# The last expert item's rows are added on TensorE by one-hot products, and the other items' rows are loaded and summed beside its last pair

### Which function is being tuned?

```python
def _moe(h, router, wg, wu, wd):
    logits = jnp.einsum('bld,de->ble', h, router)
    top_v, top_i = lax.top_k(logits, TOP_K)
    gates = jax.nn.softmax(top_v, axis=-1)
    dense_gate = jnp.sum(jax.nn.one_hot(top_i, N_EXPERTS) * gates[..., None], axis=-2)
    out = jnp.zeros_like(h)
    for e in range(N_EXPERTS):
        out = out + dense_gate[..., e:e + 1] * _swiglu(h, wg[e], wu[e], wd[e])
    return out
...
        x = x + g2 * f          # g2: one vector for the prompt rows, one for the sample rows
```

### What was edited?

The scatter of the last item goes away. Its gated rows, multiplied on VectorE by each slot's own `g2` as well, are spread on TensorE by a one-hot matrix (`pick`, row of slot against row of output) and accumulated in the PSUM banks that hold `x`. For that `x` enters the banks as an accumulating product with the identity instead of a transpose; three of the six banks are filled ahead of the last item's last `down`, three behind it. The rows of the other items are asked for by GpSimd once the last item's weight rounding has come to its third piece from the end; they land in buffers outside the weight ring. VectorE sums groups 0 and 1 within the last pair, GpSimd sums group 2. Since rows of the last item are not in `y_rows`, `y_rows` is set to zero at the start of layer 0 by five DMAs (2.36 MB) that read the cleared `ktil`.

```diff
@@ -418,7 +418,9 @@
         aX = tiles(sb("aX", 2 * 256)[:, :], 2)
         h_tok = tiles(sb("h_tok", 3 * D)[:, :], 3)
         hg_tok = sb("hg_tok", D)
-        y_tok = tiles(xring[:, 0:6 * D], 6)
+        y_tok = [h_tok[:, 0], h_tok[:, 1], h_tok[:, 2], hT[:, 0:D], hT[:, D:2 * D], hg_tok[:, :]]
+        g2_slot = sb("g2_slot", D)[:, :]
+        in_sample, in_prompt = small[:, 56:57], small[:, 57:58]
         ysb = sb("ysb", D)
         g2_tok = tiles(sb("g2_tok", 2 * D)[:, :], 2)
         g2_sb = sb("g2_sb", 128)
@@ -561,15 +563,10 @@
                 with sp.Fori(0, PAIRS // 2) as q:
                     for r in range(2):
                         load_pair(r, (i, q, e * NFX))
-            sp.wait_ge(sem("scatter_done"), n_items + 1)
-            for g, (t0, n) in enumerate(TB):
-                for r in range(2):
-                    sp.dma_start(y_tok[0:n, 2 * g + r], y_rows[T * r + t0:T * r + t0 + n, :]
-                                 ).then_inc(sem("y_loaded%d" % g), 16)
             for g, (t0, n) in enumerate(TB):
                 sp.wait_ge(sem("y_ready"), g + 1)
                 out, r0 = (y_out[0], t0) if g < 2 else (y_out[1], 0)
-                sp.dma_start(out[r0:r0 + n, :], y_tok[0:n, 2 * g]).then_inc(sem("y_stored"), 16)
+                sp.dma_start(out[r0:r0 + n, :], y_tok[2 * g][0:n]).then_inc(sem("y_stored"), 16)
             sp.wait_ge(sem("y_stored"), 48)
 
 
@@ -1132,6 +1129,14 @@
                 gate_up(i, q, r, 1)
                 down(i, q, r - 1, first)
 
+            def old_rows(g, f):
+
+                t0, n = TB[g]
+                o = use(("x_tok", g, f))
+                for k in range(4):
+                    mm(o[0:n, 128 * k:128 * k + 128], xT[:, (4 * f + k) * T + t0:(4 * f + k) * T + t0 + n], ident,
+                       start=k == 0, stop=False, skip_group_check=True)
+
             def item(i, more):
 
                 pair(i, 0, 1, True)
@@ -1151,6 +1156,9 @@
                 turn(i, q, 1)
                 if more:
                     first_gate_up(i + 1, 1)
+                else:
+                    for g, f in ((2, 0), (2, 1), (0, 0)):
+                        old_rows(g, f)
                 down(i, q, 1)
 
             invert(0)
@@ -1161,13 +1169,15 @@
             with pe.Fori(0, last_item) as i:
                 item(i, True)
             item(last_item, False)
-            for g, (t0, n) in enumerate(TB):
-                for f in range(2):
-                    o = use(("x_tok", g, f))
-                    for k in range(4):
-                        last = nc.tensor.transpose(o[0:n, 128 * k:128 * k + 128],
-                                                   xT[:, (4 * f + k) * T + t0:(4 * f + k) * T + t0 + n], ident)
-                    full(last, ("x_tok", g, f))
+            for g, f in ((0, 1), (1, 0), (1, 1)):
+                old_rows(g, f)
+            pe.wait_ge(sem("spread_ready"), 1)
+            for f in range(2):
+                pe.wait_ge(sem("last_rows"), f + 1)
+                for g, (t0, n) in enumerate(TB):
+                    name = ("x_tok", g, f)
+                    full(mm(ps(name)[0:n, :], pick[:, g, 0:n], ysb[:, 512 * f:512 * f + 512], start=False, stop=True,
+                            skip_group_check=True), name)
 
 
         @block.scalar
@@ -1564,6 +1574,8 @@
                     round_piece(i + 1, 0, 1, 0)
                     silu(i + 1, 0, 0)
                     round_piece(i + 1, 0, 1, 1)
+                if not more:
+                    return
                 act.wait_ge(sem("down_done"), i * PAIRS + (PAIRS + 2))
                 act.wait_ge(sem("scatter_done"), i + 1)
                 act.wait_ge(sem("gate_ready"), i + 1)
@@ -2226,6 +2238,33 @@
                 piece_rest(i, q, r + 1, 0)
                 multiply(i, q, r)
 
+            def sum_rows(g):
+
+                n = TB[g][1]
+                dve.wait_ge(sem("y_loaded%d" % g), 32)
+                rows = y_tok[2 * g][0:n]
+                link(v.tensor_tensor(rows, rows, y_tok[2 * g + 1][0:n], ALU.add))
+                link(v.tensor_tensor(rows, rows, g2_tok[0:n, g // 2], ALU.mult))
+
+            def spread_last():
+
+                for g in range(3):
+                    last = v.tensor_scalar(pick[:, g, :], cst[:, CIO:CIO + 128], 128.0 * g, inv_sb[:, 0:1], ALU.add, ALU.is_equal)
+                last.then_inc(sem("spread_ready"), 1)
+                v.tensor_scalar(in_sample, inv_sb[:, 0:1], SEQ - 0.5, None, ALU.is_gt).then_inc(sem("sample_known"), 1)
+                v.tensor_scalar(in_prompt, inv_sb[:, 0:1], SEQ - 0.5, None, ALU.is_lt).then_inc(sem("sample_known"), 1)
+
+            def last_rows(i):
+
+                dve.wait_ge(sem("down_done"), i * PAIRS + (PAIRS + 2))
+                dve.wait_ge(sem("scatter_done"), i + 1)
+                dve.wait_ge(sem("gate_ready"), i + 1)
+                dve.wait_ge(sem("g2_slots"), 1)
+                for f in range(2):
+                    c = slice(512 * f, 512 * f + 512)
+                    v.scalar_tensor_tensor(ysb[:, c], banks[4 + f][:, :], gate_now[:, 0:1], g2_slot[:, c], ALU.mult, ALU.mult
+                                           ).then_inc(sem("last_rows"), 1)
+
             def item(i, more):
 
                 if more:
@@ -2234,6 +2273,8 @@
                 for r in range(2):
                     pair(i, 1, r)
                 take_gate(i)
+                if not more:
+                    spread_last()
                 if more:
                     dve.wait_ge(sem("put_at"), i + 1)
                     read_inverse(i + 1)
@@ -2249,6 +2290,8 @@
                     tokens_rest(i + 1, 0)
                     piece_rest(i + 1, 0, 0, 0)
                 multiply(i, q, 1)
+                if not more:
+                    sum_rows(0)
                 if more:
                     tokens_rest(i + 1, 1)
                     piece_rest(i + 1, 0, 0, 1)
@@ -2257,6 +2300,10 @@
                 if more:
                     piece_rest(i + 1, 0, 1, 0)
                     multiply(i + 1, 0, 0)
+                if not more:
+                    sum_rows(1)
+                    last_rows(i)
+                    return
                 dve.wait_ge(sem("down_done"), i * PAIRS + (PAIRS + 2))
                 dve.wait_ge(sem("gate_ready"), i + 1)
                 v.tensor_scalar(ysb[:, 512:1024], banks[5][:, :], gate_now[:, 0:1], None, ALU.mult
@@ -2275,18 +2322,16 @@
                 item(i, True)
             item(last_item, False)
 
-            for g, (t0, n) in enumerate(TB):
-                dve.wait_ge(sem("y_loaded%d" % g), 32)
-                first = y_tok[0:n, 2 * g]
-                link(v.tensor_tensor(first, first, y_tok[0:n, 2 * g + 1], ALU.add))
-                if g == 0:
-                    dve.wait_ge(sem("g2_loaded"), 32)
-                link(v.tensor_tensor(first, first, g2_tok[0:n, g // 2], ALU.mult))
-                for f in range(2):
-                    take(dve, ("x_tok", g, f))
-                    half = y_tok[0:n, 2 * g, 512 * f:512 * f + 512]
-                    last = v.tensor_tensor(half, half, ps(("x_tok", g, f))[0:n, :], ALU.add)
-                last.then_inc(sem("y_ready"), 1)
+            for f in range(2):
+                for g, (t0, n) in enumerate(TB):
+                    name = ("x_tok", g, f)
+                    take(dve, name)
+                    if g == 2:
+                        dve.wait_ge(sem("sample_summed"), 1)
+                    half = y_tok[2 * g][0:n, 512 * f:512 * f + 512]
+                    last = v.tensor_tensor(half, half, ps(name)[0:n, :], ALU.add)
+                    if f:
+                        last.then_inc(sem("y_ready"), 1)
 
 
         @block.gpsimd
@@ -2332,6 +2377,11 @@
                 pool.dma_start(s_smp[:, :].rearrange("p (h n) -> p h n", h=HEADS),
                                state_in[l].rearrange("h k v -> k h v")).then_inc(sem("state_loaded"), 16)
                 clear_tables(l)
+                if l == 0:
+                    for t0 in range(0, 2 * T, 128):
+                        n = min(128, 2 * T - t0)
+                        pool.dma_start(y_rows[t0:t0 + n, :], ktil[0:n, 0:D]).then_inc(sem("rows_cleared"), 16)
+                    pool.wait_ge(sem("rows_cleared"), 16 * ((2 * T + 127) // 128))
                 pool.wait_ge(sem("decays_ready"), l + 1)
                 for h in range(HEADS):
                     if h >= 2:
@@ -2387,7 +2437,25 @@
             with pool.Fori(0, last_item) as i:
                 get_rows(i + 1)
                 put_rows(i)
-            put_rows(last_item)
+            pool.wait_ge(sem("sample_known"), 2)
+            pool.wait_ge(sem("g2_loaded"), 32)
+            nc.gpsimd.tensor_scalar(y_tok[0], g2_tok[:, 1], in_sample, None, ALU.mult)
+            nc.gpsimd.tensor_scalar(g2_slot, g2_tok[:, 0], in_prompt, None, ALU.mult).then_inc(sem("g2_part"), 1)
+            pool.wait_ge(sem("g2_part"), 1)
+            nc.gpsimd.tensor_tensor(g2_slot, g2_slot, y_tok[0], ALU.add).then_inc(sem("g2_slots"), 1)
```

(13 more changed lines are left out.)

### What does the profiler show before the change?

One profiled execution on the slowest core, in us unless ns is written; L12 is line 12 of the kernel. 1 busy time (PEld: TensorE's weight loads), 2 busy tenths in 40 slices (PEclk: granted clock), 3 DMA queues, 4 the chain that ended last, 5 costly groups with the idle time before them and its releaser, 6 DMA issues.

```text
span 1809.4 us, 26839 instructions
## 1 busy us (share of the span) xinstructions
PE 1660.8 (92%) x9270; PEld 1376.1 (76%) x9270; DVE 1280.4 (71%) x1482; ACT 1063.8 (59%) x1295; POOL 113.5 (6%) x117
## 2 busy tenths in 40 slices
PE   6987888999989879849999999999999999999995
PEld 3775567999978745737888888888888888888884
DVE  3455555555445554457989889988898898898985
ACT  4353444444344434446777777777777777777772
POOL 1022010000000400000001000010010000100000
PEclk8998998999989989968999999999999999999998
DMA  9860452445436123158999999999999999999992
GB/s 387 309 246 1 181 198 99 163 162 194 148 120 251 70 105 131 55 213 291 391 359 384 381 355 391 374 357 389 366 380 381 355 391 375 357 383 372 378 374 106
DMA packets 111403, 494.16 MB, mean 273 GB/s; under 512 B 8048, under 2 KB 8352, under 8 KB 98928
## 3 DMA queue, kind: packets, MB, share of 16 engines
q1 hardware_dynamic: 107136, 479.60, 70.4%
q0 software_dynamic: 3840, 12.57, 1.9%
q10 hardware_dynamic: 368, 1.19, 0.2%
HBM read 484.97 MB, written 8.35 MB: 273 GB/s over the span
## 4 chain that ended last, share of the span: by engine, by line
PE 85%; DVE 7%; ACT 3%; issue 2%; DMA 2%; DVEq 0%; SPq 0%; ACTq 0%; POOLq 0%
PE bank L1124 17%; PE bank L1092 11%; PE bank L1093 11%; PE bank L1096 11%; PE bank L597 8%; PE bank L599 7%; PE bank L598 7%; PE bank L633 2%; PE bank L1109 1%; PE bank L605 1%; PE bank L769 1%; PE bank L778 1%; DVE wm_lo L1623 1%; ACT wm_hi L1217 1%; DVE w_lo L2200 1%
## 5 line engine op out<-in xcount | busy, mean ns | idle before, releaser
L2200 DVE TENSOR_TENSOR w_lo<-xring,w_hi 128x2048 fp32r<-128x2048 f32 x224 | 513.1, 2290 | 77.0 <-ACT w_hi L1514 65.1
L1514 ACT ACTIVATE w_hi<-xring 128x2048 fp32r<-128x2048 f32 x224 | 428.0, 1911 | 5.3 <-PE bank L1096 5.3
L1092 PE MATMUL bank<-w_hi,hg_hi 128*128 128x512 f32 x896 | 362.6, 405 | 0.6 <-DVE hg_lo L2205 0.6
L1093 PE MATMUL bank<-w_hi,hg_lo 128*128 128x512 f32 x896 | 350.5, 391 | 0.0
L2200 DVE TENSOR_TENSOR wd_lo<-xring,wd_hi 128x2048 fp32r<-128x2048 f32 x112 | 256.6, 2291 | 16.9 <-ACT wd_hi L1514 15.4
L1514 ACT ACTIVATE wd_hi<-xring 128x2048 fp32r<-128x2048 f32 x112 | 215.0, 1919 | 59.0 <-PE bank L1124 58.7
L1096 PE MATMUL bank<-w_lo,hg_hi 128*128 128x512 f32 x896 | 240.8, 391 | 0.0
L1096 PEld LDWEIGHTS bank<-w_lo,hg_hi 128*128 128x128 f32 x896 | 168.6, 188 | 35.5 <-DVE w_lo L2200 0.5
L1092 PEld LDWEIGHTS bank<-w_hi,hg_hi 128*128 128x128 f32 x896 | 168.8, 188 | 33.5 <-DVE hg_lo L2205 1.0
L1093 PEld LDWEIGHTS bank<-w_hi,hg_lo 128*128 128x128 f32 x896 | 169.3, 189 | 31.4
L597 PE MATMUL bank<-hm_hi,wm_hi 128*128 128x288 f32 x480 | 152.8, 318 | 29.0 <-DVE hm_lo L1660 11.0
(11 more groups left out here) (323 smaller groups left out, 2535.5 us busy)
## 6 DMA issues: line engine op xcount, KB each, us to landing
xring<-w_moe SPq DMA_DIRECT2D x336, 1024.0 KB, 6.4
ring<-w_ada SPq DMA_DIRECT2D x32, 1536.0 KB, 8.8
ring<-w_win SPq DMA_DIRECT2D x22, 1024.0 KB, 5.1
ring<-w_up SPq DMA_DIRECT2D x22, 1024.0 KB, 4.7
ring<-w_down SPq DMA_DIRECT2D x8, 1408.0 KB, 5.9
ring<-w_wo SPq DMA_DIRECT2D x8, 1024.0 KB, 5.2
ring<-w_wqb SPq DMA_DIRECT2D x2, 1152.0 KB, 5.5
ring<-w_wkvb SPq DMA_DIRECT2D x2, 1024.0 KB, 4.7
```

The lines of the kernel that those rows point to most:

```text
L1092: mm(banks[r % 2][:, :], hg_hi[:, k], part(w_hi, k), start=k == 0, stop=False)
L1093: mm(banks[r % 2][:, :], hg_lo[:, k], part(w_hi, k), start=False, stop=False)
L1514: A(w_hi[:, p] if p < 2 else wd_hi[:, r % 2], xpiece[:, r % 2, p], ACT.Copy).then_inc(sem("hi_done"), 1)
L2200: v.tensor_tensor(lo, xpiece[:, r % 2, p], hi.bitcast(F32), ALU.subtract).then_inc(sem("lo_done"), 1)
```

### How long did it take before?

| what | us |
| --- | --- |
| median of three runs | 1812.39 (1811.21 to 1813.22) |
| the profiled execution, and its span | 1811.24, 1809.4 |
| TensorE busy over the span | 1660.8 (92%) |
| last weight piece but two of the last item rounded on ScalarE (line 1514) | 1767.53, for 1.91 |
| the scatter of the last item's rows, in the chain that ended last | 1787.08, for 3.31 |
| the load of `y_rows`, in the same chain | 1791.80, for 7.44 |
| median from issue to landing: 512 KB of `g2` rows on GpSimd's queue | 8.0 |
| memset of `ktil`, then of `hT`, in layer 0 (GpSimd), and GpSimd's next work | 37.38, 47.55, 106.39 |

### What was expected?

A serial chain behind the last `down`, not an engine, was taken to set the end: span 1799.4 us against 1809.4, 10 us gained, less 0.5 us for clearing, net about 9.5; predicted 1802.9 us, range 1799.0 to 1807.5.

### What happened to the run time?

New time over old: 0.9966, so close to no change.

The changed kernel takes 1806.02 us (median of ten runs, 1804.3 to 1809.16) against 1812.65 us of the kernel before (ten runs, 1810.18 to 1813.65): ratio 0.9966, 95% interval 0.9956 to 0.9975. That is 6.6 us between the medians, where 9.5 us were forecast.

The account below looks back on a forecast made before the run.

Parts of the forecast that it names:

- The forecast chain: Around the last `down`: TensorE's products, one add and the store end the span near 1799.4 us against 1809.4, gaining 10.
- in the last pair, where it has idled: Last pair of the last item: VectorE sums groups 0 and 1 in idle time, with no time added for them.
- the clearing of `y_rows`: At layer 0: up to 2.36 MB, 6.6 us if the weight stream has no slack; 0.5 us was taken.
- The way to the other side: Late rows hold VectorE and the last `down`, eating the 10 us, plus 6.6 us clearing: about 1817 us; slower 0.03.

### Why was the prediction right in direction and range, and where its sum failed?

**What made the kernel faster.** The rows of the other items are loaded and summed beside the last pair and no longer behind the last scatter. From the last transposes of hidden values to the end the trace shows 28.46 us before and 20.15 us after. With the load and the sums put behind the last product again, and all else of the change kept, it was 28.92 us and the kernel took 1815.43 us, ratio to before 1.0028: without the early load and the early sums nothing is gained. GpSimd's operations slowed the sums there by some 2.7 us; without that this tail would be about 26.2 us, an estimate. Against 28.46 us before, that leaves some 2 us to the scatter's removal, and against 18.14 us, the tail in which GpSimd holds nobody, some 8 us to the load and the sums.

**The forecast chain held.** The prediction summed a tail that is TensorE alone: three banks of `x`, the last down, three more banks, six one-hot products, one add, the store; it gave 10 us of gain. With the gains of the slots left out and the sample rows' sums moved to VectorE, so that GpSimd computes nothing in the last item, the chain that ended last is just this, and the tail is 18.14 us, 10.32 us shorter than before.

**The step that failed: the arithmetic put on GpSimd was counted as free.** The prediction had VectorE sum groups 0 and 1 "in the last pair, where it has idled", so that these sums cost TensorE nothing, and GpSimd's operations do not stand in its sum at all. They slowed VectorE twice, which held TensorE:

- In the middle of the last item GpSimd lays out the `g2` of each slot. VectorE's rest of a weight piece took 4.50 us instead of 2.29 us, TensorE waited 1.81 us, and its clock fell from 2.4 to 1.2 GHz for most of 4 us. The stage grew from 108.03 to 111.74 us; with the three GpSimd operations left out it was 107.99 us. The fall of the clock is not certain: three traces have this wait, the clock fell in two of them (stages of 111.74 and 111.75 us), and in the third, of the kernel with the rows asked for behind the last down, it stayed at 1.00 and the stage was 110.07 us. So the wait costs about 2.0 us, and the clock 1.7 us more when it falls.
- In the last pair GpSimd sums the sample rows while VectorE sums group 0: 2.98 and 3.25 us instead of 1.23 us each, and the last down 1.76 us late. With the sample rows' sums on VectorE they took 1.22 us each and the tail fell from 20.15 to 18.20 us.

Both together are 3.7 + 2.0 = 5.7 us in the profiled execution of the changed kernel. This is shown by traces, one of each kernel, and not by the times. By the medians the changed kernel gained 6.6 us, and the kernel in which GpSimd computes nothing in the last item 7.0 us (by its interval 5.3 to 10.1 us), which is not clearly more and not clearly less than the 9.5 us of the forecast. How often the clock falls in the runs without a trace was not seen, so what makes up the 2.9 us between forecast and medians stays open in part.

**Where luck helped.** 1806.02 us lies in the stated range, 1799.0 to 1807.5 us. The two risks that the prediction named, rows that land late and the clearing of `y_rows`, cost nothing that can be seen; that a loss it did not name still fitted into the range is luck.

**How the two engines block each other.** In the last pair the lengths fit taking turns: GpSimd's first sum ran from 1783.19 to 1785.58 us and VectorE's, begun at 1783.68, ended at 1786.66, 1.08 us behind it; GpSimd's second, begun at 1785.66, ended at 1788.87 and VectorE's second at 1789.95, again 1.08 us behind. A VectorE operation with one operand in PSUM was not slowed: in layer 0 of the changed kernel one on 128x512 took 0.69 us at 144.79 us, among GpSimd's tensor_tensor operations (142.28 to 146.79 us), and 0.69 us at 154.44 us, with GpSimd idle. The Trainium skill says, on the page "SBUF — State Buffer", in "Who interferes with whom", that a VectorE instruction with two SBUF inputs contends with a GpSimd instruction that reads SBUF, and in the page's summary that the second to issue "fully blocks until the first finishes". The trace agrees for the tensor_tensor operations: GpSimd's ran from 1708.45 to 1711.03 us, and VectorE's, begun at 1708.69, ended 2.16 us behind it, at 1713.19 us, which is about its whole length. It does not agree for GpSimd's tensor_scalar operations, which read SBUF too: the second of them ran from 1705.23 to 1708.36 us, and VectorE's subtraction, begun at 1705.89 us, ended only 0.40 us behind it. What makes the difference was not tried.

**The clearing of `y_rows`.** It was taken at 0.5 us of at most 6.6 us, on the ground that TensorE was busy throughout while DMA had some slack. It was issued at 48.40 us; VectorE's next weight rest starts at 50.31 us against 49.89 us before, and 0.41 us late it still is at 102.89 us. In the five traces with the clearing the scatter ahead of the last item is issued at 1671.45 to 1673.71 us, 1672.86 us on average, and at 1672.91 us without it. No cost is to be seen, though one of 0.5 us would hardly show among starts that lie up to 2.3 us apart.

**The way to the other side did not happen.** Rows that land too late would have held the last down. Group 0's two loads were issued from 1774.54 us on, within 1.21 us, and landed at most 7.0 us after their issue; its sum started at 1783.68 us, as soon as VectorE was free. What held the last down were VectorE's sums, slowed by GpSimd. The prediction put this way at about 1817 us, which does not follow from its own terms: the gain eaten up and the clearing at its whole 6.6 us make 1812.39 + 6.6 = 1819.0 us.

### What carries over to other kernels?

A tail of load, sums and store behind the last product is worth moving beside the product, and the part to move is what waits for DRAM: here the early load and sums brought some 8 us of the tail's gain and the scatter's removal some 2 us, by estimate. An operation put on GpSimd isn't free for VectorE: where both read SBUF with two operands, list what VectorE runs at that moment and ask whether TensorE waits for it. Compare stretches between two fixed instructions when whole runs spread by more than the effect: here the stages of the three kernels without GpSimd's slot gains agreed within 0.04 us, while the times of one kernel spread over 3 to 8 us.

### What did the runs show of the hardware that was not expected?

- VectorE's 128x2048 subtraction took 4.50 us against 2.29 us when it began 0.24 us behind a GpSimd tensor_tensor of 2.58 us, but 2.71 and 2.87 us beside GpSimd's tensor_scalar operations, which read one operand of 128x1024 and not two.
- GpSimd pays too: the two tensor_scalar operations on 128x1024, alike in shape, took 7.03 and 3.13 us; the longer began while VectorE had two long subtractions in a row (2.28 us each, not slowed). How much of the 7.03 us is that was not tried.
- The same 1.8 us of idling was followed by a granted clock of 0.57 over 4 us in the trace of the changed kernel, of 0.50 from 1713 to 1716 us in that with the sample rows' sums on VectorE, and of 1.00 in that with the rows asked for behind the last down. The price of one and the same wait nearly doubles from one trace to the other.
